# Encoder trunk on one core: half of the convolution's modulation product is computed during the first layer's expert loop

### Which function is being tuned?

```python
c_act = jax.nn.silu(c)                                     # c: (1, 1024)
for l in range(2):
    mod = (c_act @ ada_w[l] + ada_b[l])[:, None, :]        # ada_w[l]: (1024, 6144)
    sh1, sc1, g1, sh2, sc2, g2 = jnp.split(mod, 6, axis=-1)
    h = rms_norm(x, norm1_w[l]) * (1 + sc1) + sh1
    mix = attention_mixer(h, ...) if l == 0 else conformer_conv(h, ...)
    x = x + g1 * mix
    h = rms_norm(x, norm2_w[l]) * (1 + sc2) + sh2
    x = x + g2 * moe_ffn(h, ...)

def conformer_conv(h, ...):
    a = h @ pw1_w + pw1_b
    g = a[..., :1024] * jax.nn.sigmoid(a[..., 1024:])
    y = depthwise_conv(g, dw_w, width=31) + dw_b
    y = jax.nn.silu(layer_norm(y, ln_w, ln_b))
    return y @ pw2_w + pw2_b
```

### What does the change do?

The units 32 to 39 move from the convolution into the first experts' loop. After every four pairs SyncE loads one unit into a part of the shared expert's buffer, and VectorE multiplies it by its column of `c_act` and adds it to an accumulator there; after the loop four matrix products with ones sum the accumulator over the partitions, and ScalarE stores the row. The other eight units stay in the convolution, over six buffers in place of three, three ahead of the variance sums and five behind them; none is left among the taps. TensorE takes four more taps of chunk 5 from VectorE (SPLIT 24 to 20).

```diff
--- before.py
+++ after.py
@@ -255,11 +255,17 @@
         bcol = small[:, 240:336].rearrange("p (l j k) -> p l j k", l=2, j=6)
         mcol = small[:, 336:432].rearrange("p (l j k) -> p l j k", l=2, j=6)
         csil = small[:, 432:440]
+        MID_AT = 7767
+        MID_ROW = TT * D + KC * (T + 2 * PAD) + 2 * KC * T + 2 * T + (5 + CONV_W) * KC + P + 2 * T + 2 * D
+        mid_acc = W[:, MID_AT:MID_AT + ADA_N]
+        mid_unit = W[:, MID_AT + ADA_N:MID_AT + 2 * ADA_N]
+        mid_row = W[:, MID_ROW:MID_ROW + ADA_N // 4]
+        assert MID_AT + 2 * ADA_N <= MID_ROW
         mod_groups = mod_dram.rearrange("l (j q n) -> (l j) q n", j=ADA_G, q=4)
 
         def ada_buf(n):
 
-            return slot(2 if n >= 4 * KC else 3)[:, n % 3 * ADA_N:(n % 3 + 1) * ADA_N]
+            return slot(3)[:, n % 3 * ADA_N:(n % 3 + 1) * ADA_N]
 
         def load_units(sp, n0, n1):
             for n in range(n0, n1):
...
@@ -1057,8 +1063,10 @@
             ge0 = carve(NX)[0:E_N]
             rnd = carve(NX)[0:E_N]
             gslot = carve(1)
+            mid_one = count[:, 3:4]
             minus = carve(P)[0:E_N]
             ones = carve(P)
+            assert wpos[0] == MID_AT
             shared = carve(SLOT_W)
             gbias = W[:, 0:D]
 
@@ -1073,14 +1081,18 @@
                 if not isinstance(v, int) or v > 0:
                     eng.wait_ge(s, v)
 
-            def each_pair(eng, main, tail, total, no_tail=None):
+            def each_pair(eng, main, tail, total, no_tail=None, after_four=None):
 
                 half = MAIN_PAIRS // 2
                 for n in range(4):
                     main(n, n % 2, n // 2, n // 2)
+                if after_four:
+                    after_four(0)
                 with eng.Fori(1, MAIN_PAIRS // 4) as i:
                     for c in range(4):
                         main(i * 4 + c, c % 2, c // 2, i * 2 + c // 2)
+                    if after_four:
+                        after_four(i)
                 tail(None, None, None, None)
                 more = total(eng)
                 with eng.If(more > 0):
@@ -1139,7 +1151,16 @@
                             load(n, u, [sp.value_load(ids[0:1, bass.ds(n * 2 + (b - E_N), 1)],
                                                       min_val=0, max_val=E_N - 1) for b in range(2)])
 
-                    each_pair(sp, main, tail, total_blocks)
+                    def load_unit(i):
+
+                        if isinstance(i, int):
+                            sp.wait_ge(ssd_done, 1)
+                        else:
+                            sp.wait_ge(mid_added, i)
+                        sp.dma_start(mid_unit.unsqueeze(1), ada_w[1].rearrange("(p k) n -> p k n", k=KC)
+                                     [:, bass.ds(i, 1), ADA_N:2 * ADA_N]).then_inc(mid_in, 16)
+
+                    each_pair(sp, main, tail, total_blocks, after_four=load_unit if l == 0 else None)
                     if l == 0:
 
                         sp.wait_ge(d_done, 2 * MAIN_PAIRS)
@@ -1219,6 +1240,11 @@
                             pair(n, u, v, m)
 
                     each_pair(act, pair, tail, total_blocks)
+                    if l == 0:
+                        act.wait_ge(mid_summed, 1)
+                        act.copy(mid_row, banks[5][:, :]).then_inc(row_copied, 1)
+                        act.wait_ge(row_copied, 5)
+                        act.dma_start(mod_groups[4], mid_row[0:97:32, :]).then_inc(row_stored, 16)
 
                 @block.vector
                 def _(dve):
@@ -1387,7 +1413,18 @@
                         else:
                             pair(n, u, v, m)
 
-                    each_pair(dve, pair, tail, total_blocks)
+                    def add_unit(i):
+                        dve.wait_ge(mid_in, i * 16 + 16)
+                        if isinstance(i, int):
+                            dve.tensor_scalar(mid_acc, mid_unit, csil[:, 0:1], None, ALU.mult).then_inc(mid_added, 1)
+                        else:
+                            dve.wait_ge(mid_added, i)
+                            dve.tensor_copy(mid_one, csil[:, bass.ds(i, 1)]).then_inc(mid_step, 1)
+                            dve.wait_ge(mid_step, i)
+                            dve.scalar_tensor_tensor(mid_acc, mid_unit, mid_one, mid_acc, ALU.mult, ALU.add
+                                                     ).then_inc(mid_added, 1)
+
+                    each_pair(dve, pair, tail, total_blocks, after_four=add_unit if l == 0 else None)
 
                     dve.wait_ge(y_done, 1)
                     for t in range(TT):
@@ -1586,6 +1623,12 @@
                         last = pe.matmul(banks[b][:, :], zeros[:, :], pick[:, 0].rearrange("p t s -> p (t s)"),
                                          start=False, stop=True, skip_group_check=True)
                     last.then_inc(y_done, 1)
+                    if l == 0:
+                        pe.wait_ge(mid_added, KC)
+                        for q in range(4):
+                            last = pe.matmul(banks[5][32 * q:32 * q + 32, :], ones[:, 0:32],
+                                             mid_acc[:, 512 * q:512 * q + 512], start=True, stop=True)
+                        last.then_inc(mid_summed, 1)
 
 
 
@@ -1632,13 +1675,14 @@
             rs = carve(T)
             b2 = carve(D)
             gbias = carve(D)
+            assert wpos[0] == MID_ROW
             row = carve(ADA_N // 4)
             c_rep = carve(KC * 32).rearrange("p (k m) -> p k m", k=KC)
             S = hT
             VEC_CHUNKS = 6
             HALF_V = VEC_CHUNKS // 2
             BOTH = VEC_CHUNKS - 1
-            SPLIT = 24
+            SPLIT = 20
             PE_TAPS = [(BOTH, w) for w in range(SPLIT, CONV_W)] + \
                       [(m, w) for m in range(VEC_CHUNKS, KC) for w in range(CONV_W)]
             PE_BANK = {BOTH: 2, VEC_CHUNKS: 4, VEC_CHUNKS + 1: 5}
@@ -1654,7 +1698,12 @@
                 return VEC_TAPS.index((m, w)) + 1
             RING = TT * D // P
             diag = W[:, 0:TT * D].rearrange("p (i c) -> p i c", i=RING)
-            MOD_FIRST, MOD_MID, MOD_END = 4 * KC, 5 * KC, 6 * KC
+            UNIT_BUFS = 6
+            unit_in = [sem(f"unit_in{i}") for i in range(UNIT_BUFS)]
+            unit_used = sem("unit_used")
+
+            def unit_buf(i):
+                return slot(2 + i % UNIT_BUFS // 3)[:, i % 3 * ADA_N:(i % 3 + 1) * ADA_N]
 
             with nc.Block() as block:
                 @block.sync
@@ -1667,14 +1716,17 @@
                         sp.dma_start(gbias, ada_b[1, 2 * D:3 * D].partition_broadcast(P)).then_inc(gate_in, 16)
                         sp.dma_start(b2, pw2_b[0].partition_broadcast(P)).then_inc(gate_in, 16)
 
-                        sp.wait_ge(pw1_done, KC)
-                        load_units(sp, MOD_FIRST, MOD_END)
-
                         sp.wait_ge(row_stored, 16 * 5)
                         sp.dma_start(gate_bc[:, :], mod_dram[1, 2 * D:3 * D].partition_broadcast(P)
                                      ).then_inc(gate_in, 16)
 
-                    sp.wait_ge(ada_done, MOD_END)
+                    sp.wait_ge(pw1_done, KC)
+                    units = ada_w[1].rearrange("(p k) n -> p k n", k=KC)[:, :, 2 * ADA_N:3 * ADA_N]
+                    for i in range(KC):
+                        if i >= UNIT_BUFS:
+                            sp.wait_ge(unit_used, i - UNIT_BUFS + 1)
+                        sp.dma_start(unit_buf(i), units[:, i]).then_inc(unit_in[i % UNIT_BUFS], 16)
+                    sp.wait_ge(unit_used, KC)
                     sp.wait_ge(mod_in, 48)
                     load_first_pair(sp, 1, 1)
 
@@ -1715,7 +1767,6 @@
                         act.wait_ge(diag_used, PE_TAPS.index((m, CONV_W - 1)) + 1)
                         act.activation(Y[:, m], banks[PE_BANK[m]][:, 0:T], ACT.Identity, bias=vec[:, 0, m:m + 1]
                                        ).then_inc(y_act, 1)
-                    row_out(act, 4, banks[3], row)
                     half = KC // 2
                     for a in range(2):
                         act.wait_ge(cen_ready, a + 1)
@@ -1727,7 +1778,11 @@
                         act.wait_ge(yn_ready, 2 * m // KC + 1)
                         act.activation(S[:, m], Y[:, m], ACT.Silu, bias=vec[:, 2, m:m + 1],
                                        scale=vec[:, 1, m:m + 1]).then_inc(act_ready, 1)
-                    row_out(act, 5, banks[3], row)
+                    act.wait_ge(unit_used, KC)
+                    act.wait_ge(row_stored, 16 * 5)
+                    act.copy(row, banks[3][:, :]).then_inc(row_copied, 1)
+                    act.wait_ge(row_copied, 6)
+                    act.dma_start(mod_groups[5], row[0:97:32, :]).then_inc(row_stored, 16)
                     load_mod(act, 1, 3, 5, 6)
 
                 @block.vector
@@ -1807,11 +1862,17 @@
                     pe.wait_ge(c_rep_ready, 2)
                     pe.wait_ge(pads_clear, 1)
                     pe.wait_ge(ones_set, 1)
```

(22 more changed lines are left out.)

### What did one profiled run look like?

How to read it: one execution, slowest core, us unless ns; L and a number is a source line. 1 busy time by engine, 2 the same in 40 slices (tenths; PEclk the granted TensorE clock), 3 DMA queues, 4 the chain that set the end, 5 groups by cost and what they waited for, 6 DMA issues and landing times. The chain is left out here.

```text
span 1487.6 us, 18758 instructions
## 1 busy us (share of the span) xinstructions
PE 1411.2 (95%) x6860; PEld 742.3 (50%) x6860; DVE 527.8 (35%) x1227; ACT 277.3 (19%) x539; POOL 33.3 (2%) x41
## 2 busy tenths in 40 slices
PE   4999979999999999999969988999999999999996
PEld 1445455454545445454559743645454454545453
DVE  1367243232222323232327943423223232323223
ACT  1036320111111111111130430211111111111111
POOL 3020000000000000000010000000000000000000
PEclk8899979999999999999989999899999999999998
DMA  9969863999999999999870575589999999999990
GB/s 348 360 238 324 352 249 156 365 413 411 415 416 416 400 422 408 418 419 407 330 267 0 198 269 212 235 323 403 416 406 414 416 415 418 404 412 419 417 395 31
DMA packets 88159, 510.93 MB, mean 343 GB/s; under 512 B 23736, under 2 KB 25831, under 8 KB 29359
## 3 DMA queue, kind: packets, MB, share of 16 engines
q1 hardware_dynamic: 84191, 507.81, 85.0%
q10 hardware_dynamic: 3552, 2.24, 0.5%
q0 software_dynamic: 368, 0.25, 0.1%
HBM read 507.20 MB, written 3.06 MB: 343 GB/s over the span
## 5 line engine op out<-in xcount | busy, mean ns | idle before, releaser
L1572 PE MATMUL bank<-ring,W 128*64 128x512 f32 x1056 | 241.1, 598 | 0.0
L1534 PE MATMUL bank<-ring,W 128*64 128x512 f32 x1088 | 239.3, 592 | 0.9 <-DVE W L1321 0.9
L1534 PE MATMUL bank<-ring,hT 128*64 128x512 f32 x1024 | 225.2, 592 | 0.0
L1414 PE MATMUL bank<-pick,split 128*128 128x256 f32 x1120 | 166.6, 292 | 0.0
L1379 DVE SCALAR_TENSOR_TENSOR split<-bank,W,split 128x512 fp32r<-128x512 f32 x132 | 99.1, 751 | 190.1 <-ACT split L1212 185.5
L1353 DVE TENSOR_TENSOR W<-W,bank 128x256 f32<-128x256 f32 x66 | 40.9, 620 | 353.9 <-ACT W L1202 353.9
L1534 PEld LDWEIGHTS bank<-ring,W 128*64 128x64 f32 x1088 | 78.8, 137 | 154.7 <-issue 154.7
L1534 PEld LDWEIGHTS bank<-ring,hT 128*64 128x64 f32 x1024 | 73.6, 137 | 146.2 <-issue 146.2
L1513 PE MATMUL bank<-split,pickT 128*128 128x512 f32 x528 | 140.6, 408 | 3.3 <-DVE split L1379 3.3
L1414 PEld LDWEIGHTS bank<-pick,split 128*128 128x128 f32 x1120 | 142.2, 190 | 1.0 <-issue 1.0
L1212 ACT ACTIVATE split<-bank,W 128x512 fp32r<-128x512 f32 x132 | 90.7, 687 | 244.4 <-PE bank L1572 244.4
(11 more groups left out here) (246 smaller groups left out, 1037.1 us busy)
## 6 DMA issues: line engine op xcount, KB each, us to landing
ring<-in_exp_w_gate SPq DMA_DIRECT2D x132, 1024.0 KB, 9.2
ring<-in_exp_w_up SPq DMA_DIRECT2D x132, 1024.0 KB, 11.5
ring<-in_exp_w_down SPq DMA_DIRECT2D x132, 1024.0 KB, 9.9
ring<-in_ada_w SPq DMA_DIRECT2D x48, 1024.0 KB, 6.9
ring<-in_pw_w SPq DMA_DIRECT2D x4, 2048.0 KB, 10.3
ring<-in_w_in SPq DMA_DIRECT2D x4, 1952.0 KB, 12.9
ring<-in_w_out SPq DMA_DIRECT2D x1, 4096.0 KB, 16.2
ring<-in_pw_w SPq DMA_DIRECT2D x1, 4096.0 KB, 16.7
```

What stands on the lines that cost most here:

```text
L1414: last = pe.matmul(bank[:, k * QS:(k + 1) * QS], h[:, t, kk * P:(kk + 1) * P], pick[:, v, t, :], start=(t == 0 and h is H_hi), stop=(t == ...
L1534: last = pe.matmul(banks[4][64 * b:64 * b + 64, :], xgT[v][:, k, c0:c0 + 64], gu(slot(2 * u + b), k), start=(k == 0), stop=(k == KC - 1))
L1572: last = pe.matmul(banks[6 + h][64 * b:64 * b + 64, :], UT[:, j, 64 * b:64 * b + 64], down(slot(2 * u + b), j, h), start=(j == 0), stop=(j ...
```

### How fast was the old version?

| What | Value |
|---|---|
| median of three executions (lowest, highest) | 1491.4 us (1489.27, 1492.62) |
| profiled execution: its own time, its span | 1489.8 us, 1487.6 us |
| TensorE, VectorE, ScalarE busy, share of the span | 95%, 35%, 19% |
| bytes read from device memory | 507.20 MB |
| mean rate over the span | 343 GB/s |
| convolution's first pointwise product ends, second starts | 829.9 us, 892.1 us |
| convolution's phase ends (chain goes on in the next phase) | 922.15 us |
| experts' loop, one pair of experts: gate-up start to gate-up start in the chain that ended last | 998.40 to 1013.57, 15.2 us |
| gate-up product of one pair (L1534) | 6.87 us |

### What happened to the run time?

New time over old: 0.9902, so faster.

The changed kernel takes 1474.49 us (median of four, 1472.33 to 1474.87) against 1490.34 us for the kernel before (four runs). The ratio is 0.9902, with a 95% interval of 0.9878 to 0.9926: 14.6 us of 1490, between 11 and 18; the two medians themselves are 15.9 us apart.

A forecast was written before the change was run, and what follows sets the result against it. TensorE's program order was taken to set the convolution's end, and TensorE to be busy throughout the first loop. 1491.4 less 14.6 from the convolution plus 2 for loop stalls gave 1478.8; forecast 1479 us, range 1474 to 1488.

The forecast's parts named there:

- The mean was held back by TensorE's units among the taps: Convolution: without units among the taps the mean follows near 865.6 us in place of 874.3.
- The last units were held back by their loads: Convolution: five units behind the variance, loaded ahead or refilled meanwhile, take 5.3 us; the second product starts 14.6 us earlier.
- The second product was to keep its 28.4 us: Convolution: the second pointwise product starts earlier but its length stays 28.4 us.
- The loop was to pay 2 us: First experts' loop: free rate carries 4.3 of 8.4 MB, the lead absorbs the backlog, 2 us allowed for stalls.
- a lead of about 10 us: First loop: gate-up loads have 23.5 us before use and land after a median 10.6, so about 10 us can be absorbed.
- The add on VectorE and the closing sums: First loop: an add of 2.4 us falls where VectorE idles; closing sums hide behind the phase's last additions.
- The strongest way to a slower kernel: First loop: loads already at their limit, all 20 us of the eight show, 1496.8 us; slower was given 0.06.
- What follows is unchanged: Behind the convolution's second pointwise product: the rest of the kernel keeps its time, adding no term to the sum.

### Why was the prediction right, and where its sizes were off?

The prediction was 1479 us, 12.4 less than the 1491.4 it started from; measured were 1474.5, 14.6 less by the ratio. The main cause of the gain is that the convolution's second pointwise product starts 15.3 us sooner after its first (47.1 us in place of 62.4), because two waits are gone. The two profiled executions differ by 14.9 us: these 15.3 and 0.7 in the second product, less 1.4 that the first loop's pairs give back, and 0.2 net in stretches whose differences stay open.

**The mean was held back by TensorE's units among the taps.** Predicted: without them the mean comes 8.7 us sooner and VectorE's taps set it. Measured: the centring (VectorE's subtraction of the layer norm's mean) starts 36.1 us after the first product in place of 44.6, 8.6 sooner, and the last wait ahead of it is 0.60 us for VectorE's taps. With all sixteen units put back into the convolution, eight of them among the taps, six buffers and the new split kept, it starts 45.9 us after: the units' place alone moves it by 9.9 us. The split of the taps was not undone by itself; with the units among the taps, the four more taps on TensorE go with a centring 1.3 us later than before (45.9 against 44.6). With the units gone VectorE's taps come last, so the four that it lost, of 0.4 us each, would make up 1.6 of the 8.6 us: an estimate, not tried.

**The last units were held back by their loads.** Predicted: loaded ahead, the five units behind the variance end 47.7 us after the first product and the second product starts there. Measured: the product starts at 47.1 and waits 0.31 us for the first activation behind the last unit, which ends at 46.8. The five units took 4.50 us where 5.3 were counted, so the activations and not the units set the start. These begin 10.3 us after the centring in both kernels (874.33 to 884.65 us before); the prediction counted 10.9. With three buffers in place of six, and all else as changed, the way from the centring to the second product is 17.6 us, as before (17.8); with six it is 11.1, in the changed kernel and with sixteen units alike. Mean and loads add up: 8.6 and 6.7 are 15.3. The gain here was forecast as 14.6 (892.13 less 877.4 is 14.7).

**The second product was to keep its 28.4 us; it took 27.7.** This is a mis-sized term. In the kernel before, the granted clock of TensorE was 0.59 and 0.56 of full while the last units waited and the product began, nearer the lower of its two levels (1.2 and 2.4 GHz); in the changed kernel it is 1.00. The table by stretch of the kernel before, then of the changed one (columns: stretch, its length, busy time and count for the matrix products, weight loads, VectorE, ScalarE, GpSimd, then clock, DMA share, GB/s):

```profile
886.00:890.00 4.00, 2.15 (x12) 0.20 (x8) 0.00 (x0) 2.69 (x6) 0.00 (x0) 0.59 1.00 412
890.00:894.00 4.00, 3.73 (x11) 1.23 (x12) 2.45 (x2) 0.58 (x1) 0.00 (x0) 0.56 0.18 72
```

```profile
878.00:882.00 4.00, 3.69 (x12) 1.63 (x9) 3.93 (x4) 4.00 (x9) 0.00 (x0) 1.00 0.00 0
```

With three buffers the waits are back, the granted clock is 0.50, the lower level, from 878 to 886 us, the units slow from 1.07 to 1.94 us each, and the product takes 29.6 us.

**The loop was to pay 2 us; its pairs paid 1.4.** The prediction counted 4.3 MB that the loop's free rate could carry, about 10 us of backlog for the rest, and a lead of about 10 us to hold it (the lead is how much sooner a load is issued than it must be to land in time). Measured: the rate rose from an uneven 414 to a flat 422 GB/s, the median landing time of an up-projection's load grew to 19.5 us in the loop's last 112 us, where it was 10.9 before, and only then two pairs came 0.4 and 0.9 us late, each within 0.4 us of the landing of its last load (21.8 and 22.6 us after the issue). The same two pairs are late in the kernel with three buffers, whose loop is the same (15.66 and 16.14 us), and in none of the three kernels that load no unit there. That the lead was nearly used up, and that loads are not free in this loop, is shown by doubling them: eight more megabyte loads made the loop 19.9 us longer and the kernel 19.6. The strongest way to a slower kernel, all 20 us of the first eight loads showing, is thus what the second eight did; the first eight escaped it by the lead.

**The add on VectorE and the closing sums were to be hidden.** They are: an add takes 2.35 us where 2.4 was estimated, the pairs keep their 15.15 to 15.26 us until the backlog bites, and from the phase's closing products to the start of the next phase it takes 5.96 us where it took 5.95 before.

**What stays open.** "What follows is unchanged" leaves differences that the change does not explain: 2.6 us less ahead of the first loop, 2.7 less from the second loop's first pair to the end, 2.1 and 1.5 us more in the second layer's routing and in the first pointwise product, 1.5 us more between the first loop's last pair and its closing products. They nearly cancel, -0.2 us in sum. The routing took 39.5 to 41.7 us and the first pointwise product 61.3 to 63.4 in kernels that have the same code there, so these go with the execution. The wait ahead of the closing products may not: it was 3.07 us here and 3.03 with three buffers, 1.6 to 2.2 in the kernels without units in the loop, but 1.9 with twice the loads, and the profile names nothing that ended it. If it belongs to the loads, the loop paid 2.8 us and not 1.4. Whether the kernel before was really slower at its start and its end (237.4 us to the first pair, against 231.8 to 234.8 in the five other profiles) was not tried.

### What carries over to other kernels?

Work that waits on loads and stands in the program ahead of a product that others wait for is paid twice, by its own time and by its waits; look for the engine whose long idle time ends on it (here 9.04 us of VectorE). A loop bounded by one engine can take foreign loads as far as its lead reaches: count the time from a load's issue to its use, less its landing time, over the whole loop. Where the limit (422 GB/s here) is only a little above the loop's own rate (414), a lead once used up hardly comes back. Before half of a change is left out to see its price, ask whether the data it makes steers later work.

### What did the runs show of the hardware?

One core reading weights sustained 419 to 424 GB/s for some 450 us, in the changed kernel and with twice the loads, with a DMA share of 1.0. The Trainium skill, "DMA: Bandwidth & Descriptors", section "Measured (HBM→SBUF, 128 partitions, SWDGE, issued from GpSimd)", has 425 GB/s for 16 MB on a single core whose pair is idle; the trace agrees, with loads of 1 MB kept in flight. The section "Where 436 GB/s comes from" of the same page of the Trainium skill lets about 358 GB/s, half of what one memory stack gives, bind transfers from device memory; the trace's 422 is above that, and the measurement decides for a core that runs alone.

A wait of 3.48 us for a load cost more than itself: the granted clock was 0.57 in the 3.2 us behind it, the lower level (1.2 of 2.4 GHz) for most of them, and the gate-up product took 8.42 us in place of 7.04. The Trainium skill, "TensorE: Matmul & The Clock Gate", section "What's actually happening", says that the throttled state is the default and that activity releases it; the trace agrees, with 0.57 behind the wait and 1.00 in the 6 us of unbroken work after that.
